# Eight sums of squares in one run, forget picks ahead of the first query product, low parts at other attention steps

**Trace summary.** One profiled execution on the slowest core, in us unless ns is written; L12 is line 12 of the kernel. 1 busy time (PEld: TensorE's weight loads), 2 busy tenths in 40 slices (PEclk: granted clock), 3 DMA queues, 4 the chain that ended last, 5 costly groups with the idle time before them and its releaser, 6 DMA issues.

```text
span 751.6 us, 10895 instructions
## 1 busy us (share of the span) xinstructions
PE 720.3 (96%) x4129; PEld 500.5 (67%) x4132; DVE 452.3 (60%) x776; ACT 328.5 (44%) x579; POOL 83.9 (11%) x87
## 2 busy tenths in 40 slices
PE   8899998999998999999999999999999999999997
PEld 3597886654785343354354256877889888888885
DVE  1597788899555211221131156978768999998543
ACT  2474212587524001110110046755556777777333
POOL 0000041033000000000000000040001344434000
PEclk9999999999999999999999999999999999999999
DMA  9995769736178999999999997106305455495101
GB/s 376 399 384 238 281 228 370 274 109 228 60 283 336 389 424 428 427 405 427 428 430 420 420 426 296 84 1 249 116 1 180 169 212 203 148 426 228 57 1 56
DMA packets 21259, 199.50 MB, mean 265 GB/s; under 512 B 2369, under 2 KB 2881, under 8 KB 4833
## 3 DMA queue, kind: packets, MB, share of 16 engines
q1 hardware_dynamic: 20304, 195.35, 64.8%
q0 software_dynamic: 624, 3.28, 1.3%
q10 hardware_dynamic: 288, 0.30, 0.1%
HBM read 197.86 MB, written 1.05 MB: 265 GB/s over the span
## 4 chain that ended last, share of the span: by engine, by line
PE 72%; DVE 11%; DMA 11%; ACT 3%; issue 2%; POOL 1%; SPq 0%; DVEq 0%; ACTq 0%; POOLq 0%
PE banks L1796 12%; PE banks L2070 10%; PE banks L2112 8%; PE banks L1334 6%; PE banks L1833 6%; DMA ring<-in_w_up 5%; PE banks L2074 5%; DMA ring<-in_w_col 2%; PE banks L1751 2%; DMA ring<-in_w_mod 2%; PE banks L1579 2%; PE banks L1580 2%; PE banks L1581 2%; DVE w_lo L2161 2%; DVE nmax L2355 2%
## 5 line engine op out<-in xcount | busy, mean ns | idle before, releaser
L2161 DVE TENSOR_TENSOR w_lo<-ring,w_hi 128x1024 fp32r<-128x1024 f32 (+1 forms) x123 | 147.5, 1204 | 52.8 <-ACT w_hi L1192 24.1
L1796 PE MATMUL banks<-ring,att 128*64 128x512 f32 x448 | 112.9, 593 | 3.0 <-DMA ring<-in_w_up 2.8
L2070 PE MATMUL banks<-h_both,w_hi 128*128 128x512 f32 x320 | 80.1, 392 | 0.0
L1796 PEld LDWEIGHTS banks<-ring,att 128*64 128x64 f32 x448 | 38.2, 137 | 61.8 <-issue 54.8
L890 ACT ACTIVATE w_hi<-ring 128x1024 fp32r<-128x1024 f32 x50 | 51.8, 1052 | 29.9 <-PE banks L1334 18.2
L2070 PEld LDWEIGHTS banks<-h_both,w_hi 128*128 128x128 f32 x320 | 57.5, 189 | 10.3
L2575 DVE TENSOR_TENSOR front<-front,banks 128x512 f32<-128x512 f32 x8 | 5.5, 687 | 95.9 <-PE banks L1796 95.9
L1187 ACT ACTIVATE w_hi<-ring 128x1024 fp32r<-128x1024 f32 x44 | 46.3, 1052 | 8.3 <-PE banks L2096 4.5
L2074 PEld LDWEIGHTS banks<-h_both,w_lo 128*128 128x128 f32 x320 | 43.7, 190 | 3.1
L2074 PE MATMUL banks<-h_both,w_lo 128*128 128x256 f32 x320 | 44.6, 282 | 0.0
L2548 DVE SCALAR_TENSOR_TENSOR ysb_lo<-banks,slot_w,ysb_hi 128x512 fp32r<-128x512 f32 x16 | 12.0, 750 | 52.2 <-ACT ysb_hi L1092 28.9
(11 more groups left out here) (398 smaller groups left out, 1530.4 us busy)
## 6 DMA issues: line engine op xcount, KB each, us to landing
ring<-in_w_up SPq DMA_DIRECT2D x21, 2048.0 KB, 9.8
ring<-in_w_down SPq DMA_DIRECT2D x9, 2048.0 KB, 12.9
ring<-in_w_in SPq DMA_DIRECT2D x8, 2048.0 KB, 18.7
ring<-in_w_gate SPq DMA_DIRECT2D x8, 2048.0 KB, 15.0
ring<-in_w_col SPq DMA_DIRECT2D x13, 1024.0 KB, 5.7
ring<-in_w_up SPq DMA_DIRECT2D x12, 1024.0 KB, 7.9
ring<-in_w_down SPq DMA_DIRECT2D x9, 1024.0 KB, 13.9
ring<-in_w_out SPq DMA_DIRECT2D x4, 2048.0 KB, 8.2
```

Of the source, the lines that this page charges most:

```text
L1796: last = nc.tensor.matmul(bank[2 + j][CAP * e:CAP * (e + 1), :], xs[:, k, at:at + CAP], gate_or_up(n + e, k, odd), start=(k == (4 if turne ...
L2070: nc.tensor.matmul(dst.rearrange("p (a t) -> p a t", a=2), granule(w_hi, j, g)[:, k, :], h2_both[:, :, k, :], start=(k == 0), stop=False, ...
L2161: return V.tensor_tensor(dst, src, high.bitcast(F32), ALU.subtract)
```

**Old kernel.**

| what | before |
|---|---|
| median of 3 runs | 754.61 us (753.75 to 755.84) |
| the profiled execution, its time | 753.44 us |
| its span in the trace | 751.6 us |
| TensorE matmul (PE) busy | 720.3 us (96%) |
| VectorE (DVE) busy | 452.3 us (60%) |
| ScalarE (ACT) busy | 328.5 us (44%) |
| granted TensorE clock, mean | 0.997 |
| strips of `v_a` and their sums (443 to 463 us) | PE busy 19.49 us of 20 |
| to the attention's start (476 to 501 us) | PE busy 24.02 us of 25 |
| middle of the attention (514 to 533 us) | PE busy 15.84, DVE busy 17.44 us of 19 |

**Computes.**

```python
def second_block(x, norm_mix_g, w_in, f_bias, sg_ln_g, sg_w, sg_b, w_out, norm_ffn_g, w_up, w_conv, b_conv, w_down, norm_final_g):
    h = rms_norm(x, norm_mix_g[l])
    z = h @ w_in[l]                       # u_a | v_a | q_b | k_b | v_b | f_logit
    u_a = jax.nn.gelu(z[..., 0:512], approximate=False)
    v_a = jax.nn.gelu(z[..., 512:1024], approximate=False)
    ...
    f_logit = z[..., o:o + N_HEADS_B] + f_bias[l].astype(z.dtype)
    out_a = spatial_gating(u_a, v_a, sg_ln_g[l], sg_w[l], sg_b[l])
    out_b = forgetting_attention(q_b, k_b, v_b, f_logit)
    x = x + jnp.concatenate([out_a, out_b], axis=-1) @ w_out[l]
    x = x + conv_ffn(rms_norm(x, norm_ffn_g[l]), w_up[l], w_conv[l], b_conv[l], w_down[l])
    return rms_norm(x, norm_final_g)

def forgetting_attention(q, k, v, f_logit):
    c = jnp.cumsum(jax.nn.log_sigmoid(f_logit.astype(jnp.float32)), axis=1)
    ...
    s = jnp.einsum('bhtd,bshd->bhts', qi, k) * scale
    s = s + ci[..., :, None] - c[:, :, None, :]
    ...
```

**Patch.** The sums of squares of the second mixer's norm no longer stand one by one between the strip tiles; all eight are issued together ahead of the last tile. The product that picks the forget logits goes ahead of the first query product, and on VectorE the forget steps go ahead of low part 10 and of the first query rows. The low parts 19 to 23 (the last key chunk and the first four of the output projection) move to later steps of the attention.

```diff
-PROD2 = (... [("q", 0, "D"), ("f", 0, "D"),
+PROD2 = (... [("f", 0, "D"), ("q", 0, "D"),
...
-BANK2 = [0, 1, 2, 3, 5, 4, 0, 6, ...]
+BANK2 = [0, 1, 2, 3, 4, 5, 0, 6, ...]
@@ strips_of_va (TensorE)
                 for k in range(KD):
...
-                    if k > 0:
-                        mixer_sum(k - 1)
                     if k == KD - 1:
-                        mixer_sum(k)
+                        for m in range(KD):
+                            mixer_sum(m)
                     pe.wait_ge(chunk_hi[1], c + 1)
                     pe.wait_ge(h2_hi_done, k + 1)
@@ TensorE
             product2("u", 1)
+            product2("f", 0)
             product2("q", 0)
-            product2("f", 0)
             product2("k", 0)
@@ VectorE
             layer_norm_end()
+            forget()
             chunk_to_lo(1, CHUNK2, 10)
+            forget_end()
             dve.wait_ge(f_copied, 2)
             head_rows("q", 0)
-            forget()
             chunk_to_lo(1, CHUNK2, 11)
-            forget_end()
             head_rows("k", 0)
@@ VectorE, beside_attention(s)
-                split = {3: 16, 4: 17, 5: 18, 6: 19, 7: OUT2, 8: OUT2 + 1, 11: OUT2 + 2, 12: OUT2 + 3}
+                split = {3: 16, 4: 17, 5: 18, 8: 19, 9: OUT2, 12: OUT2 + 1, 13: OUT2 + 2, 14: OUT2 + 3}
```

More of the change, by code:

```diff
@@ L101 @@
 W_IN = {"ql": (0, QL), "naq": (QL, 512), "kvl": (QL + 512, 288), "nak": (QL + 800, 512), "nav": (QL + 1312, 512)}
-PROD2 = ([("va", i, "A") for i in range(2)] + [("u", i, "A") for i in range(2)] + [("q", 0, "D"), ("f", 0, "D"),
+PROD2 = ([("va", i, "A") for i in range(2)] + [("u", i, "A") for i in range(2)] + [("f", 0, "D"), ("q", 0, "D"),
          ("k", 0, "D"), ("q", 1, "D"), ("rows", 0, "D"), ("cq", 0, "D")] + [("nck", i, "A") for i in range(4)] + [("k", 1, "D")]
          + [("v", i, "A") for i in range(2)] + [(kind, i, "D") for i in range(2, 4) for kind in ("q", "k")])
-BANK2 = [0, 1, 2, 3, 5, 4, 0, 6, 1, 1, 4, 5, 0, 6, 7, 6, 7, 6, 7, 6, 7]
+BANK2 = [0, 1, 2, 3, 4, 5, 0, 6, 1, 1, 4, 5, 0, 6, 7, 6, 7, 6, 7, 6, 7]
 SCORE_BANK = (0, 1, 5)
```

**Outcome.** The kernel now needs 1.0% less time.

| | before | after |
|---|---|---|
| median, first timing | 755.23 us (4 runs, 753.75 to 756.27) | 746.75 us (4 runs, 746.56 to 748.66) |
| ratio, 95% interval | | 0.9895 (0.987 to 0.9919) |
| median, timed again | 755.11 us (11 runs) | 748.87 us (6 runs, 745.12 to 749.95) |
| ratio, 95% interval | | 0.99 (0.9877 to 0.9923) |
| profiled execution, its time / span | 753.44 / 751.6 us | 746.56 / 744.7 us |

The kernel became about 1% faster. The predicted gain was 4.6 us. The ratio is an estimate of its own over the runs, with its interval, and need not equal the quotient of the two medians beside it. The picks in the table are the small products that gather the sums for each token, right behind the last strip tile.

A forecast was written before the change was run, and what follows sets the result against it. TensorE was taken to set the pace in the strips, VectorE in the attention from step 6 on. Gains of 2.85 + 0.1 + 1.7 = 4.65 us gave 750.0 us, 80% between 748.6 and 752.0 us.

The forecast's parts named there:

- the sums of squares: Second mixer's strips: six single sums and the last pair, 3.86 us of TensorE time, become about 1.0 us; 2.85 us less.
- A side reason of the forecast: Strips: eight sums in one run take about 1.0 us, like eight router products with four row groups in turn (1.00 us).
- The forget steps: Forget picks: the 0.71 us log sigmoid wait goes, most returns as the query product's wait for its low part; 0.1 us gain.
- The attention: Attention from step 6: two of three moved low parts leave VectorE's chain, less some new wait; about 1.7 us gain.
- The other side: Low parts at steps 13 and 14 delay last scalings; later weight ring release delays feed-forward transfer some 4 us; about 755 us.
- that stage shifted whole: Feed-forward stage after the attention: bound by TensorE, it should shift whole.

**Why the prediction was wrong.**

The forecast was 750.0 us, a gain of 4.6 us; measured were 746.75 us and, timed again, 748.87 us, about 1% below the kernel before (ratios 0.9895 and 0.99). The second lies inside the stated range of 748.6 to 752.0 us, the first below it.

- **The main cause is the sums of squares.** With them alone in one run the kernel took 749.55 us against 755.53 us (ratio 0.9936), and its strip stage (from the second pair of strip products to the picks, the small products that gather the sums for each token) went from 16.19 to 11.99 us, which is 4.2 of the 5.8 us that the whole change is worth from the strips on.
- **The step that failed was the size of that term.** The prediction had the mechanism, TensorE's own time between the strips, but charged each sum only the 0.55 us that its own row of the chain shows and came to 2.85 us; the stage gave 4.14 us. It left out what a sum does to its neighbour: the strip pair behind a sum took 0.66 us, one behind another strip pair 0.46 us (a pair is two products of one line). An interruption costs 0.75 us, six of them 4.5 us, less 0.44 us for the longer run: 4.1 us. The missing 1.3 us stood in the trace of the kernel before, in the rows right behind the sums (0.66, then 0.47 and 0.46 us for the same shape), which the sum left out. With 4.1 us for this term the same sum would have come to about 748.7 us, near the second timing; the first one is not explained by it alone (last point).
- **Why an interruption is dear.** The sums use 32 columns of weights, the strip products 128. At each change between the two, TensorE's weight loads stopped for 0.36 us ahead of the sum and 0.41 us behind it; with sums of 128 columns at the same places neither stop was there, and the pair behind the sum took 0.47 us. The Trainium skill has a rule for such a change in "TensorEngine Tiling (Array Packing)", Key Properties: "Changing tiling mode (not just tile) drains the TensorE". The trace agrees: two sums in one interruption cost 0.56 + 0.20 us and single ones 0.55 + 0.20, so the change of form is paid and not the sum. The Trainium skill, "TensorE: Matmul & The Clock Gate", Step-by-step: what each phase is for, has weight loads pulled ahead of running matmuls when they use other rows of the array or its background weight buffer. The trace shows that between strip products (weights loaded from 448.31 us for a pair whose own time begins at 448.69 us) and hardly at all at a sum (447.42 us for 447.49 us). Where the products ahead of a change had two columns each (the picks), the next loads followed without a stop, so the price is shown for changes behind long products only.
- **A side reason of the forecast fell.** It compared the sums with a run whose four row groups take turns. In the order 0, 4, 1, 5, 2, 6, 3, 7, where every second sum shares its group with the one ahead, the eight took 1.02 us instead of 1.00. The number carried over; that neighbours use different groups was not the reason.
- **The forget steps were forecast right.** The forecast let one wait go and another come, with 0.1 us left over. The 0.71 us wait for the log sigmoid went, and 0.82 us of wait for the query product's low part came in its place: 0.10 us of gain. This part was read from the two traces and not run alone.
- **The attention was forecast right in kind and nearly in size.** 1.7 us were forecast, 1.54 us came; with the low parts moved alone the stages were 1.56 us shorter. Up to the third of its four value products (attention weights times v) 2.6 us were gained, net of a new wait of 0.79 us for the low part of step 12; behind it 1.06 us went back, where TensorE waits 0.85 us for a scaling that stands behind the low parts of steps 13 and 14.
- **The other side came in part.** One fear was that the low parts at steps 13 and 14 hold up the last scalings: they do, by the 0.85 us above. The other was that later low parts delay the weight ring and a transfer of the first feed-forward tiles by some 4 us; no run shows such a delay. From the last value product to the end of the span the kernel takes 212.23 us after (744.7 - 532.47) and 212.29 us before (751.6 - 539.31): that stage shifted whole.
- **What is left of the first timing.** It was 8.5 us below the median of before, 2.7 us more than the 5.8 us of the stages. In its profile 1.05 us of it lies ahead of the strips. There the start follows the clock granted in stages that nobody changed: 444.41 us with 1.00 throughout (the sums alone in one run), 445.24 us with 0.92 from 80 to 100 us (the changed kernel), 446.29 us with 0.91 from 120 to 140 us (the kernel before), 448.46 us with 0.91 and 0.83 in the two (the changed kernel timed again). Whole times go with the clock too: four runs of the kernel before with a mean clock of 0.990 took 757.32 to 757.79 us, four with 0.997 took 752.32 to 753.91 us. When the changed kernel was timed again, the medians differed by 6.2 us. So most of the rest is likely that scatter, but this is not shown for all of it: among runs with a mean clock of 0.996 or 0.997 the medians are 753.8 us before (8 runs) and 746.7 us after (5 runs), 7.0 us apart, and 5.8 us would be a ratio of 0.9923, just outside the first interval. About a microsecond more than the stages show stays open.

**What to carry to other kernels.**

Charge a small product that stands between larger ones of another form with its own row and with the excess of the product behind it; both can be read in the chain of waits by comparing that product with its like further on. Gather such products into one run, even at the price of a later start, as long as what needs their result has time to spare (here VectorE copies the sums at 455.75 us, while TensorE works on the last strip tile until 457.29 us, and the picks behind it did not wait). When work is moved off one step of a pipeline to a later step, count it again where it lands: here 1.06 of 2.6 us came back.

**What was not expected of the hardware.**

The granted clock differs from execution to execution in stages that are the same. In the profile of a kernel that differs from the one before only in that the sums are issued two by two, it fell in two places. The windows view (stretch, length, busy time of PE, PEld, DVE, ACT, POOL with counts, granted clock, DMA share, GB/s) and what TensorE did just before:

```profile
76.33 3.65 PE L1311 MATMUL banks<-con,att 128*128 128x1 f32 x28
```

```profile
79.00:80.00 1.00, 1.00 (x6) 1.00 (x7) 1.00 (x3) 0.00 (x0) 0.00 (x0) 0.50 0.98 385
...
85.00:86.00 1.00, 1.00 (x4) 0.77 (x4) 0.00 (x0) 0.00 (x0) 0.00 (x0) 0.65 0.52 209
```

```profile
126.00:128.00 2.00, 0.52 (x1) 0.50 (x2) 2.00 (x3) 0.00 (x0) 0.00 (x0) 0.66 1.01 434
```

```profile
127.48 2.05 PE L1479 MATMUL banks<-osb,front 128*128 128x512 f32 x2 [3.72 <-DVE osb L2266]
```

From 79 to 85 us the clock was 0.50 of full, the lower of its two levels (1.2 GHz), and it fell while TensorE, busy without a gap, ran 28 products of a single column each; it fell again while TensorE stood idle for 3.72 us, and was 0.50 from about 127 to 133 us. In the kernel with the run of eight sums as its only change the same 28 products stand at the same place (76.53 us), and the clock stayed at 1.00 in all of the first 200 us. That kernel began its strips at 444.41 us and this one at 449.79 us, 5.4 us apart. The clock that was not granted adds up to (1.00 - 0.97) x 20 us from 60 to 80 us, (1.00 - 0.86) x 20 from 80 to 100 us and (1.00 - 0.83) x 20 from 120 to 140 us, 6.8 us of full clock, which is enough for that, though TensorE was busy for only 16.28 of the last 20 us. A difference of 5 us between two single profiles of a kernel like this one must first be read against its start; only stages that are measured from a common event told the parts of the change apart here.

With 128 columns of weights instead of 32, a sum between strips takes 0.43 us; a narrow one in a run of eight takes 0.125 us (1.00 / 8). The wide one takes about as long as its two weight loads (0.42 us); what paces the narrow ones was not tried.
